# Waits reordered in the first pairs, heads, gates and branches of a hybrid decoder block, and 24 identity turns while x is loaded

## The chip, the core and the metric

One NeuronCore of a Trainium2 chip runs the whole program. The metric is the device time of one execution in microseconds (us), the median of three runs. Engines: TensorE (PE; its weight loads are listed apart as PEld), VectorE (DVE), ScalarE (ACT), GpSimd (POOL) and SyncE (SP), which issues most of the transfers.

## The reference

One decoder layer on 1024 tokens of 1024 channels, all in float32:

```python
h = rmsnorm(x, norm_g)
sb_q, sb_k, sb_v, sb_z, hg_q, hg_f, hg_i, hg_z, gate_logits = split(h @ w_in)
sb_o = sb_attention(sb_q, sb_k, sb_v)         # 8 heads of 128, stick-breaking weights
u_sb = (sb_o * silu(sb_z)) @ w_sb_proj
f = lb + (1 - lb) * sigmoid(hg_f)             # 8 heads, a decayed linear recurrence
hg_o = rmsnorm(hgrn2_chunked(silu(hg_q), 1 - f, log(f), hg_i), hg_norm_g)
u_hg = (hg_o * silu(hg_z)) @ w_hg_proj
gate_sb, gate_hg = split(sigmoid(gate_logits + b_gate))
return rmsnorm(x + (gate_sb * u_sb + gate_hg * u_hg) @ w_out, final_norm_g)
```

## The kernel before

Every float32 product is made of three matmuls: each operand is split into a high part (rounded by ScalarE) and a low part (raw minus high), and high x high, high x low and low x high are summed in a PSUM bank.

**Start.** x comes in eight tiles of 128 tokens. ScalarE sums their squares (`norm_tiles`), VectorE scales them (`scale_x`), TensorE turns them by a transpose against the identity (`turn_x`). The small vectors (`small_rows`: gains, biases) are turned by one more transpose (L1876) and copied by VectorE (L1209); ScalarE needs them for the first `a_hi`. The first two pairs of column panels, query and key, then value and z of head 0, are multiplied in four blocks each (`first_block`, L1895). In the second pair `SECOND_BLOCKS` gives the order of the blocks (tokens, panel) and the banks; `take_second` (ScalarE) copies each block out: panel 0 to `turn_in`, panel 1 to `z_out`. `differences(0)` (VectorE) subtracts neighbouring rows of `turn_in` into `v_diff`, which TensorE turns in `turn_values`.

**Pairs.** All further column panels of `w_in` are taken two at a time by seven products P1 to P7 of half-size blocks (Strassen's scheme, `project`, L1680). For each pair n, GpSimd and ScalarE prepare the weights: ScalarE writes `b_hi` (`split`), GpSimd sums raw blocks (`sum_t7`, `sum_t5`, `sum_t6`) and writes `b_lo`, in `SPLIT_ORDER`. The token operands of the seven products are made once, at the start; the last of them is that of P3: ScalarE's `sum_high(P3)`, then VectorE's `low_sum(P3)`, counted by `s_ready`. TensorE waits for `s_ready` of 4 before `second_half(0)`, the first work after the second pair. VectorE and ScalarE take the products out of PSUM (`take_u2`, `take_u3`, `take_c22`, `take_c12`, `take_c21`), and `product_waits` holds a later product until its bank is free.

**Heads.** Each head has four pairs. In a loop of seven rounds, `first_half` multiplies two pairs beside the recurrence of the head before (`take_level`: `grow` scales two tiles, `copy_predicated` places scores), and `second_half` the other two beside the attention of this head: `sigmoids` (ScalarE) makes `kappa` from the scores, `weigh` (VectorE scans) its running product, `turn` (TensorE, L1750) waits for it. `invert` (reciprocals of a quarter tile) and `normalize` end the recurrence of the head before; its result is stored by SP.

**Gates.** Eight more pairs make the gates; beside them VectorE multiplies and splits the attention results (`osb_multiply`, `osb_gate`, `osb_low`).

**Branches.** Eight panels of `w_sb_proj`, then eight of `w_hg_proj` (`branch_panel`, L1984), each with two halves b in banks 0 and 1. ScalarE and GpSimd split a panel's weights (`split_panel`, `panel_ready`), VectorE multiplies the banks by the gate (`gate_sb`, counted by `gated`) and splits the recurrence's results (`split_ohg`).

The order on every engine is the order in which the code is written; each engine waits on semaphores. The wait before the loop of heads is

```python
pe.wait_ge(block_taken, 5)
pe.wait_ge(s_ready, 4)
pe.wait_ge(const_made, CONSTANTS)
second_half(0)
```

## Time and profile before

| | |
|---|---|
| runs (3) | 1368.13, 1368.88, 1370.21 us; median 1368.88 |
| the profiled execution | 1370.41 us, of which its span is 1368.7 |
| TensorE busy | 1332.9 us (97%) |
| VectorE, GpSimd, ScalarE busy | 868.1, 705.0, 549.2 us |
| chain that ended last | TensorE 80%, VectorE 9%, issue 4%, GpSimd 3%, ScalarE 2% |

A row of the timeline gives the start in us from the span's begin, the duration, the engine, the line of the kernel, the operation with its tiles, and in brackets how long the engine sat idle before it and what it waited for. A matmul's row is longer than its share of the engine, since matmuls overlap: those with 512 columns start some 0.23 us apart. The granted clock is 1.00 at 2.4 GHz and 0.50 at 1.2 GHz.

### The profile page before, as it was taken

What the parts mean: (1) busy time and instruction counts of PE and PEld (TensorE: products, weight loads), DVE (VectorE), ACT (ScalarE), POOL (GpSimd) and SP (SyncE); (2) the same over time, 40 slices, a digit from 0 to 9 for tenths busy, and PEclk for the clock granted to TensorE, in tenths of its full rate; (3) what the DMA queues carried; (4) which work ended last, traced back from release to release, by engine and by line L of the source; (5) the groups of instructions that cost most, each with busy time, mean ns of one, the idle gap of its engine ahead of it and who ended that gap; (6) DMA issues with size and microseconds to landing.
All of it is one profiled execution on the core that took longest, in us unless ns stands there. A gap on an engine that the chain in (4) does not pass through costs nothing.

```text
span 1368.7 us, 22944 instructions
## 1 busy us (share of the span) xinstructions
PE 1332.9 (97%) x8369; PEld 1108.3 (81%) x8369; DVE 868.1 (63%) x1076; ACT 549.2 (40%) x899; POOL 705.0 (52%) x475
## 2 busy tenths in 40 slices
PE   7999999999999999999999999999999989999998
PEld 6888788788788888878878888887878878788886
DVE  5848767865865776786587577668553634645223
ACT  7653355245345335534535433553444421101121
POOL 5655655554664565555465456555688522223210
PEclk9999999999999999999999999999999999999999
DMA  5121111311112111121112111114452476333602
GB/s 185 31 77 63 32 62 33 93 62 32 63 58 66 63 32 62 40 86 62 32 64 76 48 64 32 62 52 136 168 201 93 150 247 193 123 92 124 206 25 100
DMA packets 128221, 119.41 MB, mean 87 GB/s; under 512 B 3920, under 2 KB 110464, under 8 KB 128128
## 3 DMA queue, kind: packets, MB, share of 16 engines
q1 hardware_dynamic: 118816, 92.81, 21.5%
q10 hardware_dynamic: 9312, 25.19, 5.3%
q8 instruction: 79, 1.29, 0.4%
q14 instruction: 14, 0.11, 0.0%
HBM read 88.63 MB, written 29.36 MB: 86 GB/s over the span
## 4 chain that ended last, share of the span: by engine, by line
PE 80%; DVE 9%; issue 4%; POOL 3%; ACT 2%; ACTq 1%; DMA 0%; DVEq 0%; POOLq 0%
PE banks L1680 43%; PE banks L1984 11%; PE banks L2006 6%; PE banks L1760 5%; PE banks L1738 3%; DVE scT L1446 3%; PE banks L1750 2%; PE banks L1819 1%; POOL b_sum L631 1%; POOL b_lo L631 1%; DVE hk L1173 1%; PE banks L1794 1%; PE banks L1895 1%; PE banks L1821 1%; PE banks L1814 1%
## 5 line engine op out<-in xcount | busy, mean ns | idle before, releaser
L1680 PE MATMUL banks<-a_hi,b_hi 128*128 128x512 f32 x1064 | 432.7, 407 | 5.7 <-DVE gate_out L1173 2.9
L1680 PE MATMUL banks<-a_hi,b_lo 128*128 128x512 f32 x1064 | 416.9, 392 | 0.0
L1680 PE MATMUL banks<-a_lo,b_hi 128*128 128x512 f32 x1064 | 415.7, 391 | 0.0
L631 POOL TENSOR_TENSOR b_lo<-w_raw,b_hi 128x512 fp32r<-128x512 f32 x106 | 161.3, 1531 | 239.0 <-ACT b_hi L733 239.0
L631 POOL TENSOR_TENSOR b_lo<-b_sum,b_hi 128x512 fp32r<-128x512 f32 x114 | 169.7, 1489 | 149.4 <-ACT b_hi L733 149.4
L1680 PEld LDWEIGHTS banks<-a_hi,b_hi 128*128 128x128 f32 x1064 | 200.2, 188 | 45.3 <-issue 4.6
L1680 PEld LDWEIGHTS banks<-a_hi,b_lo 128*128 128x128 f32 x1064 | 199.8, 188 | 44.1
L1680 PEld LDWEIGHTS banks<-a_lo,b_hi 128*128 128x128 f32 x1064 | 200.7, 189 | 35.9
L733 ACT ACTIVATE b_hi<-b_sum 128x512 fp32r<-128x512 f32 x114 | 71.9, 631 | 151.7 <-POOL b_sum L631 146.8
L717 POOL TENSOR_TENSOR w_lo<-w_raw,w_hi 128x1024 fp32r<-128x1024 f32 x20 | 54.9, 2748 | 141.4 <-ACT w_hi L733 141.4
L631 POOL TENSOR_TENSOR b_sum<-w_raw 128x512 f32<-128x512 f32 x68 | 102.1, 1502 | 0.0
L912 ACT ACTIVATE wT<-banks 128x512 f32<-128x512 f32 (+2 forms) x96 | 47.2, 492 | 115.8 <-PE banks L1750 100.1
L1310 DVE TENSOR_TENSOR_SCAN kappa<-kappa,spared 128x128 f32<-128x128 f32 x64 | 31.1, 496 | 86.7 <-ACT kappa L925 85.7
L733 ACT ACTIVATE w_hi<-w_raw 128x1024 fp32r<-128x1024 f32 x20 | 21.0, 1060 | 147.9 <-DVE y_sum L1173 85.4
L1760 PEld LDWEIGHTS banks<-wT,v_tok 128*128 128x128 f32 x576 | 74.1, 191 | 5.2
L1173 DVE TENSOR_TENSOR u<-banks,u 128x512 f32<-128x512 f32 x76 | 51.7, 680 | 41.8 <-ACT u L733 33.9
L1760 PE MATMUL banks<-wT,v_tok 128*128 128x128 f32 x576 | 74.5, 275 | 0.0
L733 ACT ACTIVATE b_hi<-t 128x512 fp32r<-128x512 f32 x38 | 24.0, 633 | 124.8 <-POOL t L631 124.8
L1173 DVE TENSOR_TENSOR hk<-hk,forget 128x512 f32<-128x512 f32 x56 | 73.2, 1308 | 0.0
L1315 DVE TENSOR_TENSOR_SCAN kappa<-kappa 128x128 f32<-128x128 f32 (+6 forms) x56 | 71.9, 1284 | 2.0
L631 POOL TENSOR_TENSOR b_lo<-t,b_hi 128x512 fp32r<-128x512 f32 x38 | 55.1, 1450 | 31.1 <-ACT b_hi L733 31.1
L733 ACT ACTIVATE b_hi<-w_raw 128x512 fp32r<-128x512 f32 x106 | 64.7, 630 | 4.1 <-DMA w_raw<-in_w_in 2.7
(217 smaller groups left out, 2549.9 us busy)
## 6 DMA issues: line engine op xcount, KB each, us to landing
w_raw<-in_w_in SPq DMA_DIRECT2D x72, 512.0 KB, 5.0
gate_d<-gate_out SPq DMA_DIRECT2D x16, 512.0 KB, 3.6
gate_in<-gate_d ACTq DMA_DIRECT2D x32, 256.0 KB, 2.8
x_tok<-in_x SPq DMA_DIRECT2D x8, 512.0 KB, 6.3
z_d<-z_out SPq DMA_DIRECT2D x8, 512.0 KB, 2.7
hz_d<-z_out SPq DMA_DIRECT2D x8, 512.0 KB, 2.7
osb_d<-o_sb SPq DMA_DIRECT2D x8, 512.0 KB, 6.4
ohg_d<-hq SPq DMA_DIRECT2D x8, 512.0 KB, 2.9
```

The source lines that it names most:

```text
L631: return nc.gpsimd.tensor_tensor(dst, a, b, op)
L717: nc.gpsimd.tensor_tensor(lo, w_raw[:, t % 2, :, :], hi.bitcast(F32), ALU.subtract).then_inc(panel_ready, 1)
L733: return nc.scalar.activation(dst, src, ACT.Copy)
L912: nc.scalar.activation(wT[:, first:first + n, :].rearrange("p t e -> p (t e)"), turned[:, 0:n * P], ACT.Identity, scale=-1.0, bias=1.0).th ...
L1173: return v.tensor_tensor(dst, a, b, op)
L1315: last = v.tensor_tensor_scan(others, others, others, kappa[j % 2][:, S - P:S - P + 1], ALU.mult, ALU.min)
L1446: v.reciprocal(quarter(scT, i), quarter(scT, i)).then_inc(recip_done, 1)
L1680: last = mm(bank, w[:, s, k, :], t[s][:, k, :], start=opens and k == 0 and z == 0, stop=k == QUAD - 1 and z == 2, skip_group_check=not opens)
L1738: last = mm(banks[:, bank + c, 0:m], tile(q, j), k[:, c * m:(c + 1) * m], start=z == 0, stop=z == 2)
L1760: last = mm(tile(attended, j % 4), v_tok[:, i, :], wT[:, i, :], start=i == 0, stop=i == j)
L1984: last = mm(pj[b], w[:, c, k, :], halfs(o[k], b), start=k == 0 and z == 0, stop=k == KT - 1 and z == 2)
L2006: last = mm(dst, tile(y[k], i), w[:, first:first + n, k, :], start=k == 0 and z == 0, stop=k == KT - 1 and z == 2)
```

## The change

Ahead of the first transposes TensorE turns the identity 24 times. VectorE scales the fourth tile of x before it copies the small vectors, no longer after. In the second pair both blocks of panel 0 come first, ScalarE takes them first, and `differences(0)` stands ahead of `low_sum(P3)`; ScalarE splits two weight blocks before it takes the third block. In a head, `take_c22` goes between `grow` and the placing of scores of level 3, and the last inversion with `normalize` goes behind the first two `weigh` and `take_u2`. In the gates, all but the first `osb_multiply` of a pair go behind `take_c22`. In the branches panel 0 runs tile by tile over both halves, panel 1 is split and the first recurrence result fetched earlier, the last `gate_sb(t, 0)` goes ahead of the last `split_ohg`, and the first panel of `w_hg_proj` waits for one split tile at a time.

```diff
--- before.py
+++ after.py
@@ -45,7 +45,7 @@
-SECOND_BLOCKS = {(1, 0): 4, (1, 1): 5, (0, 0): 6, (0, 1): 7}
+SECOND_BLOCKS = {(1, 0): 4, (0, 0): 5, (1, 1): 2, (0, 1): 3}
...
@@ -131,7 +131,7 @@
-        return {P2: PRODUCTS + 3, P3: PRODUCTS + 3, P4: 2 * PRODUCTS, P6: PRODUCTS}.get(s, 1)
+        return {P2: PRODUCTS + 2, P3: PRODUCTS + 2, P4: 2 * PRODUCTS, P6: PRODUCTS}.get(s, 1)
...
@@ -795,7 +795,7 @@
-                    act.wait_ge(product_done, PRODUCTS + 2)
+                    act.wait_ge(product_done, PRODUCTS + 3)
...
@@ -855,15 +855,15 @@
             take_second(1, 0, 1).then_inc(p1_copied, 2)
+            take_second(0, 0, 2).then_inc(first_taken, 2)
+            for t in SPLIT_ORDER[2:4]:
+                split(2, t)
             act.wait_ge(qk_split, 2)
-            take_second(1, 1, 2).then_inc(block_taken, 5)
+            take_second(1, 1, 3).then_inc(block_taken, 5)
...
             nc.scalar.activation(lb[:, :], lb_low, ACT.Sigmoid).then_inc(lb_step, 1)
-            for t in SPLIT_ORDER[2:4]:
-                split(2, t)
-            take_second(0, 0, 3).then_inc(first_taken, 2)
...
@@ -1117,16 +1117,19 @@
+            split_panel(1, w_hi[:, 1, :, :])
             fetch_gate(0)
+            fetch_ohg(0)
...
             act.wait_ge(product_done, PRODUCTS * N_PAIRS)
-            fetch_ohg(0)
...
                 need(act, panel_done, 2 * t)
-                split_panel(t + 1, w_hi[:, (t + 1) % 2, :, :])
+                if t > 0:
+                    split_panel(t + 1, w_hi[:, (t + 1) % 2, :, :])
...
@@ -1204,10 +1207,9 @@
-            scale_x(0, 3)
+            scale_x(0, 4)
...
             v.tensor_copy(small[:, :], xT_bank(KT - 1)[:, SMALL_AT:SMALL_AT + 6 * KT]).then_inc(small_ready, 1)
-            scale_x(3, 1)
...
@@ -1243,10 +1245,6 @@
             low_sum(P5, raw_s1, 3)
-            low_sum(P3, raw_s4, 4)
-            dve.wait_ge(lb_step, 2)
-            v.tensor_scalar(one_m_lb[:, :], lb[:, :], -1.0, 1.0, ALU.mult, ALU.add).then_inc(lb_step, 1)
-            dve.wait_ge(lb_step, 3)
...
@@ -1316,7 +1314,11 @@
             def differences(h):
-                dve.wait_ge(block_taken, 5 * (4 * h + 1) + 5)
+                if isinstance(h, int) and h == 0:
+                    dve.wait_ge(p1_copied, 2)
+                else:
+                    dve.wait_ge(block_taken, 5 * (4 * h + 1) + 5)
...
@@ -1403,11 +1405,13 @@
-            def take_level(a, u):
+            def take_level(a, u, between=None):
...
                 even, odd = grow(u)
+                if between is not None:
+                    between()
...
@@ -1461,8 +1465,9 @@
                 if attend:
-                    take_level(a, 3)
-                take_c22(pairs[0], n, h)
+                    take_level(a, 3, lambda: take_c22(pairs[0], n, h))
+                else:
+                    take_c22(pairs[0], n, h)
...
@@ -1490,16 +1495,17 @@
                 if attend:
-                    for i in range(1, 4):
-                        invert(a, i)
+                    invert(a, 1)
+                    invert(a, 2)
...
                 n = 4 * h + 2
-                if attended_before:
-                    normalize(h - 1)
...
                 take_u2(QF_PAIR, n)
+                if attended_before:
+                    invert(h - 1, 3)
+                    normalize(h - 1)
...
@@ -1525,7 +1531,10 @@
             differences(0)
-            dve.wait_ge(const_made, SPARED_MADE)
+            low_sum(P3, raw_s4, 4)
+            dve.wait_ge(lb_step, 2)
+            v.tensor_scalar(one_m_lb[:, :], lb[:, :], -1.0, 1.0, ALU.mult, ALU.add).then_inc(lb_step, 1)
+            dve.wait_ge(lb_step, 3)
...
@@ -1565,8 +1574,7 @@
             take_u3(n, n)
-            take_level(a, 3)
-            take_c22(GATE_PAIR, n)
+            take_level(a, 3, lambda: take_c22(GATE_PAIR, n))
...
@@ -1595,10 +1603,12 @@
                 if not last_pair:
-                    for e in OSB_TIMES_Z[g]:
-                        osb_multiply(e)
+                    osb_multiply(OSB_TIMES_Z[g][0])
...
                 take_c22(GATE_PAIR, n)
+                if not last_pair:
+                    for e in OSB_TIMES_Z[g][1:]:
+                        osb_multiply(e)
...
@@ -1623,9 +1633,9 @@
                     split_ohg(t - 1)
+                gate_sb(t, 0)
...
                     split_ohg(t)
-                gate_sb(t, 0)
...
@@ -1668,6 +1678,9 @@
+            for i in range(24):
+                nc.tensor.transpose(banks[:, KT - 1, i % 4 * P:(i % 4 + 1) * P], ident[:, :], ident[:, :])
...
@@ -1945,15 +1958,15 @@
                     pe.wait_ge(s3_made, QUAD)
-                if i == 1:
+                if i == 2:
                     pe.wait_ge(w_ready, 2 * PRODUCTS)
-                if i == 2:
...
-            pe.wait_ge(block_taken, 5)
+            pe.wait_ge(p1_copied, 2)
+            pe.wait_ge(first_taken, 2)
...
@@ -1967,32 +1980,43 @@
+            def branch_tile(b, c, k, hi, lo):
+                for z, (w, o) in enumerate(((w_hi, hi), (w_hi, lo), (w_lo, hi))):
+                    last = mm(pj[b], w[:, c, k, :], halfs(o[k], b), start=k == 0 and z == 0, stop=k == KT - 1 and z == 2,
+                              skip_group_check=True)
+                return last
...
                 for b in range(2):
-                    if isinstance(t, int) and t + first == 0:
-                        pe.wait_ge(block_taken, 5 * N_PAIRS - 4)
-                        if b == 1:
-                            pe.wait_ge(first_taken, N_PAIRS)
-                    else:
-                        pe.wait_ge(gated, 2 * t + (2 * first + b - 1))
+                    pe.wait_ge(gated, 2 * t + (2 * first + b - 1))
...
                         if by_tile and b == 0:
-                            pe.wait_ge(osb_split, max(OSB_ORDER.index(i) for i in range(k + 1)) + 1)
-                        for z, (w, o) in enumerate(((w_hi, hi), (w_hi, lo), (w_lo, hi))):
-                            last = mm(pj[b], w[:, c, k, :], halfs(o[k], b), start=k == 0 and z == 0, stop=k == KT - 1 and z == 2)
+                            pe.wait_ge(ohg_split, k + 1)
+                        last = branch_tile(b, c, k, hi, lo)
...
-            branch_panel(0, 0, 0, osb_hi, osb_lo, by_tile=True)
+            pe.wait_ge(panel_ready, 1)
+            pe.wait_ge(block_taken, 5 * N_PAIRS - 4)
+            pe.wait_ge(first_taken, N_PAIRS)
+            for k in range(KT):
+                pe.wait_ge(osb_split, max(OSB_ORDER.index(i) for i in range(k + 1)) + 1)
+                for b in range(2):
+                    last = branch_tile(b, 0, k, osb_hi, osb_lo)
+                    if k == KT - 1:
+                        last.then_inc(panel_done, 1)
...
                 branch_panel(2 * i + 3, 1, 0, osb_hi, osb_lo)
-            pe.wait_ge(ohg_split, KT)
-            with pe.Fori(0, KT // 2 - 1) as i:
-                branch_panel(2 * i, 0, KT, ohg_hi, ohg_lo)
-                branch_panel(2 * i + 1, 1, KT, ohg_hi, ohg_lo)
+            branch_panel(0, 0, KT, ohg_hi, ohg_lo, by_tile=True)
+            branch_panel(1, 1, KT, ohg_hi, ohg_lo)
+            with pe.Fori(0, KT // 2 - 2) as i:
+                branch_panel(2 * i + 2, 0, KT, ohg_hi, ohg_lo)
+                branch_panel(2 * i + 3, 1, KT, ohg_hi, ohg_lo)
...
```

Place 1: ScalarE in the second pair, from the split of weight block P7 on (`b_hi<-b_sum` first row). `t` is the sum for P6, `a_hi_54<-raw_a` is `sum_high(P3)`, `turn_in` and `z_out` are `take_second`. Before:

```order
L733 ACTIVATE b_hi<-b_sum 128x512 [waits product_done,raw_sum]
L733 ACTIVATE turn_in<-banks 128x512 [waits product_done]
L733 ACTIVATE z_out<-banks 128x512 [waits product_done,qk_split]
L733 ACTIVATE a_hi_54<-raw_a_127 128x2048 [waits product_done,s4_made]
L863 ACT_TABLE_LOAD
L863 ACTIVATE lb<-small 128x8 [waits lb_step]
L733 ACTIVATE b_hi<-t_75 128x512 [waits product_done,raw_sum]
L733 ACTIVATE b_hi<-b_sum 128x512 [waits product_done,raw_sum]
L733 ACTIVATE turn_in<-banks 128x512 [waits product_done]
L733 ACTIVATE b_hi<-w_raw 128x512 [waits product_done,w_loaded] x2
L733 ACTIVATE z_out<-banks 128x512 [waits product_done]
```

With the change:

```order
L733 ACTIVATE b_hi<-b_sum 128x512 [waits product_done,raw_sum]
L733 ACTIVATE turn_in<-banks 128x512 [waits product_done] x2
L733 ACTIVATE b_hi<-t_75 128x512 [waits product_done,raw_sum]
L733 ACTIVATE b_hi<-b_sum 128x512 [waits product_done,raw_sum]
L733 ACTIVATE z_out<-banks 128x512 [waits product_done,qk_split]
L733 ACTIVATE a_hi_54<-raw_a_127 128x2048 [waits product_done,s4_made]
L866 ACT_TABLE_LOAD
L866 ACTIVATE lb<-small 128x8 [waits lb_step]
L733 ACTIVATE b_hi<-w_raw 128x512 [waits product_done,w_loaded] x2
L733 ACTIVATE z_out<-banks 128x512 [waits product_done]
```

The splits of P6 (`b_hi<-t`) and P5, which wait for `raw_sum`, moved from behind `sum_high(P3)` and the table load to ahead of it.

Place 2: VectorE in a head of the loop, where `second_half` begins (`kappa` rows are `weigh`, `u` is `take_u2`, `hq<-hq,scT` is `normalize`). Before:

```order
L1446 RECIPROCAL scT<-scT 128x256 [waits rms_done] x3
L1173 TENSOR_TENSOR hq<-hq,scT 128x1024 [waits on_done,recip_done]
L1307 ISA
L1310 SCALAR_TENSOR_TENSOR kappa_95<-kappa_95,spared 128x128 [waits sig_done]
L1307 REGISTER_ALU
L1310 SCALAR_TENSOR_TENSOR kappa_96<-kappa_96,spared 128x128 [waits sig_done]
L1313 ISA
L1315 SCALAR_TENSOR_TENSOR kappa_96<-kappa_96 128x128 [waits own_done]
L1260 REGISTER_ALU
L1254 ISA [waits p1_copied]
L1173 TENSOR_TENSOR u_78<-banks,u_79 128x512 [waits product_done]
```

With the change:

```order
L1450 RECIPROCAL scT<-scT 128x256 [waits rms_done] x2
L1305 ISA
L1308 SCALAR_TENSOR_TENSOR kappa_95<-kappa_95,spared 128x128 [waits sig_done]
L1305 REGISTER_ALU
L1308 SCALAR_TENSOR_TENSOR kappa_96<-kappa_96,spared 128x128 [waits sig_done]
L1311 ISA
L1313 SCALAR_TENSOR_TENSOR kappa_96<-kappa_96 128x128 [waits own_done]
L1258 REGISTER_ALU
L1252 ISA [waits p1_copied]
L1176 TENSOR_TENSOR u_78<-banks,u_79 128x512 [waits product_done]
L1450 RECIPROCAL scT<-scT 128x256 [waits rms_done]
L1176 TENSOR_TENSOR hq<-hq,scT 128x1024 [waits on_done,recip_done]
```

One reciprocal and the normalization moved behind three scans and `take_u2`.

Place 3: ScalarE where the branches begin (`w_hi<-w_raw` is a panel's split). Before:

```order
L1036 ACTIVATE gate_out_131<-gate_out_131,small 128x1024 [waits block_taken]
L733 ACTIVATE osb_hi_139<-osb_raw_163 128x1024 [waits osb_gated]
L1118 DMA gate_in<-gate_d 128x512 [waits raw_sum] x2
L1036 ACTIVATE gate_out_130<-gate_out_130,small 128x512 [waits block_taken]
L1056 DMA ohg_raw_204<-ohg_d 128x1024 [waits product_done,gate_stored1,gate_stored0]
L1057 DMA z_in_212<-hz_d 128x1024
L1056 DMA ohg_raw_205<-ohg_d 128x1024
L1057 DMA z_in_213<-hz_d 128x1024
L733 ACTIVATE w_hi<-w_raw 128x1024 [waits panel_loaded1]
```

With the change:

```order
L1036 ACTIVATE gate_out_131<-gate_out_131,small 128x1024 [waits block_taken]
L733 ACTIVATE osb_hi_139<-osb_raw_163 128x1024 [waits osb_gated]
L733 ACTIVATE w_hi<-w_raw 128x1024 [waits panel_loaded1]
L1118 DMA gate_in<-gate_d 128x512 [waits raw_sum] x2
L1056 DMA ohg_raw_204<-ohg_d 128x1024
L1057 DMA z_in_212<-hz_d 128x1024
L1036 ACTIVATE gate_out_130<-gate_out_130,small 128x512 [waits block_taken]
L1056 DMA ohg_raw_205<-ohg_d 128x1024 [waits product_done,gate_stored1,gate_stored0]
L1057 DMA z_in_213<-hz_d 128x1024
```

The split of panel 1 moved from behind the fetches, which wait for the gates' stores, to ahead of them; the first fetch of a recurrence result moved ahead of the last gate.

## Rows read from the trace of the kernel before

**Rows 1.** The page's part 1: busy time, share of the span, instructions.
```profile
PE 1332.9 (97%) x8369; PEld 1108.3 (81%) x8369; DVE 868.1 (63%) x1076; ACT 549.2 (40%) x899; POOL 705.0 (52%) x475
```

**Rows 2.** TensorE's waits over the span: line <- releaser: us in total, times, longest.
```profile
PE banks L1750 <- DVE kappa L1310: 6.8, 7, 1.0
...
PE banks L1984 <- POOL w_lo L717: 3.4, 1, 3.4
...
PE banks L1680 <- DVE gate_out L1173: 2.9, 4, 1.8
...
PE banks L1680 <- DVE k_raw L1173: 2.8, 7, 0.4
...
PE banks L1724 <- DVE v_diff L1322: 1.5, 1, 1.5
...
PE banks L1984 <- DVE y_sum L1173: 1.2, 1, 1.2
...
PE banks L1984 <- DVE osb_lo L1173: 0.6, 1, 0.6
```

**Rows 3.** Stretches: from:to, length, TensorE's busy us (x), granted clock, DMA share, GB/s.
```profile
15.70:19.13 3.43, 2.92 (x7) 0.51 0.17 66
...
66.90:70.30 3.40, 1.87 (x10) 1.00 0.38 154
...
1104.57:1111.40 6.83, 5.79 (x14) 0.50 0.98 341
```

**Rows 4.** Timeline of the start: start, us, engine, line, operation [idle before <- releaser].
```profile
9.78 0.20 ACT L746 ACTIVATE rstd<-rstd 128x1 f32<-128x1 f32 x1
...
10.38 1.15 ACT L733 ACTIVATE first_b_hi<-w_raw 128x512 fp32r<-128x512 f32 x2 [0.40 <-DMA w_raw<-in_w_in]
...
12.51 0.21 DVE L1209 COPY small<-banks 128x48 f32<-128x48 f32 x1 [2.96 <-PE banks L1876]
...
12.82 1.38 DVE L1181 TENSOR_SCALAR x_tok<-x_tok,rstd 128x1024 f32<-128x1024 f32 x1
...
14.69 2.42 ACT L781 ACTIVATE a_hi<-banks,small 128x512 fp32r<-128x512 f32 x4 [3.15 <-PE banks L1673]
...
16.21 0.79 PE L1895 MATMUL banks<-a_hi,first_b_hi 128*128 128x512 f32 x1 [0.86 <-DVE a_lo L1185]
```

**Rows 5.** Timeline of the second pair's end, engine by engine.
```profile
45.49 2.28 DVE L1173 TENSOR_TENSOR a_lo<-raw_s,a_hi 128x2048 fp32r<-128x2048 f32 x1
...
57.34 1.91 ACT L733 ACTIVATE a_hi<-raw_a 128x2048 fp32r<-128x2048 f32 x1
...
61.29 3.22 POOL L631 TENSOR_TENSOR t<-w_raw,b_sum 128x512 f32<-128x512 f32 x1
...
64.55 0.63 ACT L733 ACTIVATE b_hi<-t 128x512 fp32r<-128x512 f32 x1 [3.77 <-POOL t L631]
...
65.54 0.39 PE L1680 MATMUL banks<-a_hi,b_hi 128*128 128x512 f32 x1
...
70.30 1.09 PE L1724 MATMUL banks<-ident,v_diff 128*128 128x128 f32 x8 [1.54 <-DVE v_diff L1322]
```

**Rows 6.** Timeline inside one head of the loop (VectorE and TensorE).
```profile
409.16 4.97 DVE L1446 RECIPROCAL scT<-scT 128x256 f32<-128x256 f32 x3
...
414.16 1.23 DVE L1173 TENSOR_TENSOR hq<-hq,scT 128x1024 f32<-128x1024 f32 x1
...
415.85 0.33 PE L1750 MATMUL banks<-ident,kappa 128*128 128x128 f32 x1 [0.97 <-DVE kappa L1310]
...
417.73 0.75 DVE L1315 TENSOR_TENSOR_SCAN kappa<-kappa 128x256 f32<-128x256 f32 x1
...
423.62 0.49 PE L1750 MATMUL banks<-ident,kappa 128*128 128x128 f32 x3
```

**Rows 7.** Timeline where the branches begin (ScalarE and GpSimd).
```profile
1102.02 1.06 ACT L733 ACTIVATE w_hi<-w_raw 128x1024 fp32r<-128x1024 f32 x1 [4.95 <-issue]
...
1103.22 2.34 POOL L717 TENSOR_TENSOR w_lo<-w_raw,w_hi 128x1024 fp32r<-128x1024 f32 x1 [15.80 <-ACT w_hi L733]
```

## Prediction

> **What bounds the kernel.** I read the page first. TensorE is busy in 1332.9 us of a span of 1368.7, 97% [rows 1], so the other engines' hours cost nothing by themselves: only what makes TensorE stand, or run at its lower clock, can be won, some 36 us in all, and part of that is the loading before and the storing after. Then I read TensorE's waits [rows 2]: seven waits for `kappa` (6.8 us), seven for `k_raw` (2.8), four for `gate_out` (2.9), one for the low part of a branch panel (3.4), one each for `v_diff` (1.5), `y_sum` (1.2) and `osb_lo` (0.6). The reader is to see that no single wait matters much and that nearly all of them are named by an edit. Third, the granted clock [rows 3]: it is 0.51 in the 3.4 us in which the first blocks begin, after TensorE had waited for x, and 0.50 for 6.8 us after the branch wait of 3.4 us; beside the `v_diff` wait of 1.5 us it stays at 1.00. Last come the timelines of the four places [rows 4 to 7].
>
> **Start.** The fourth tile of x could be scaled when its root is ready at 9.98, but VectorE stands first at the copy of the small vectors, which waits for TensorE's slow transposes until 12.51, and scales at 12.82 [rows 4]. With the order turned the tile is scaled at 10.2 and done between 11.0 and 11.6 (0.8 alone, an estimate from half of 1.38; 1.38 as the row has it). The 24 turns of the identity run while no tile is there. If they raise the clock, the three earlier tiles are turned as they come and the small vectors wait for nobody; ScalarE's first `a_hi` then follows its own weight split, which ends at 11.53, instead of starting at 14.69. That is 3.2 us, and the first block moves from 16.21 to 13.0. VectorE, ScalarE and GpSimd hang on this chain up to the second pair, so I shift everything there by 3.2. Bounds: 4.5 if the low clock of the first block is regained as well (it cost half of 2.9 busy us [rows 3]), which I don't take, since the last tiles of x come no earlier than ScalarE's sums; 1.5 if the identity turns leave the clock low and the transposes stay as slow as they are. **-3.2.**
>
> **Second pair.** Here I expect a loss. `v_diff` no longer holds TensorE, since panel 0 comes out first: the wait at 70.30 [rows 5] goes. But TensorE also waits for `s_ready` of 4, and its last part, `low_sum(P3)`, has moved back. It needs `sum_high(P3)`, which ScalarE now does only after the splits of P6 and P5, and that of P6 waits for GpSimd's sum `t`. In times of the trace before, without the shift: `t` took 3.22 from 61.29, because VectorE's operation on 2048 columns was in the way; the subtraction that now stands there has half the columns, and the 2048 take 2.28 alone [rows 5], so `t` ends about 1.1 earlier, at 63.4. Then ScalarE: two splits and one block copy, 0.63 each by the row and overlapped a little, 1.7; `sum_high(P3)` 1.91; VectorE's low part 2.28; handoffs, 0.1. That is 69.4, where TensorE is ready at 65.54: a wait of 3.9. From there to the turn of `v_diff` it has 3.2 us of work (65.54 to the begin of the 1.54 wait at 68.76), so the turn starts at 72.6 instead of 70.30, a loss of 2.3; with the sum's rounding I take 2.2. Bounds: a gain of 1.5 if `low_sum(P3)` came in time after all, a loss of 3.5 if GpSimd's `t` is not earlier. **+2.2.**
>
> **The clock there.** A wait of 3.9 us is longer than that of 3.4 after which the clock fell to 1.2 GHz, and far longer than that of 1.5 which left it at 2.4 GHz [rows 3]. I let it fall. The nearest rows price it: 3.4 us at the low clock cost 1.7 of work, the 6.8 us after the branch wait 3.4. I take 1.7, since the work behind the wait is dense; the bounds are 0 and 3.4. The Trainium skill, page "TensorE: Matmul & The Clock Gate", section "HAM oscillation — how this bites in real kernels", speaks against this edit: it says that a long wait between bursts of matmuls throttles the array again and that the restart is paid at each such wait. By that rule the sum is the one below; without it, 1.7 us less. **+1.7.**
>
> **Heads.** In each of the seven rounds three inversions (4.97) and the normalization (1.23) stand ahead of the first `weigh`, and the turn of `kappa` at 415.85 waits 0.97 for it [rows 6]. The last inversion (a third of 4.97, 1.7) and the normalization now come after two `weigh` and `take_u2`; the first `kappa` is ready 2.9 us earlier, and all seven waits go: -6.8 [rows 2]. What they now delay is the third `weigh`. As the work before it is the same, only in another order, it ends where it did, at 418.5, and the turn that reads it comes at 423.62 [rows 6], or 1 us earlier: some 4 us are left. SP's store of the normalized tile starts some 2 us later; the tile is written again only when this pair's products up to P2 are done, and two of them, 12 matmuls each, still stand between. In level 3 `take_c22` now goes ahead of the placing of scores, and the seven waits for `k_raw` of 0.4 go: -2.8 [rows 2]; the next level starts at the same moment. Bounds: nothing gained if a later turn takes over each wait, 9.6 and a little for the pipeline's refill if none does. **-9.6.**
>
> **Gates.** Of the four waits (2.9 [rows 2]) that of 1.8 is in a pair with a single `osb_multiply`, which still goes ahead of `take_c22`, so it stays. Of the other 1.1 I take 0.7, since one more pair has a single multiplication. **-0.7**, bounds 0 and 2.9.
>
> **Branches.** Panel 1 was split by ScalarE at 1102.02, after a wait for the gates' stores, and its low part by GpSimd from 1103.22, 2.34 long [rows 7]; TensorE stood 3.4. Now the split goes right behind the last `osb_hi`, earlier by the 4.95 that ScalarE stood idle before it at the least; then the low part, which ended at 1105.6, is there at 1100.6, and TensorE, which stood 3.4 until 1105.6, needs it at 1102.2. The wait goes, and with it the 6.8 us at half clock that follow [rows 3], which held 3.4 of lost work; so does the 0.6 for `osb_lo`, since panel 0 now needs its last tiles later. What comes instead: both halves of panel 0 end within 0.7 us, so panel 1 waits for `gate_sb(0, 0)`, 0.3 (a half ends three matmuls, about 0.7, ahead of the other, against 0.7 of VectorE and two handoffs). The first fetch, moved ahead, uses queue time that the last gate's store used before; the 1.6 us by which panel 1 is early cover that. **-7.1**, bounds -4 (the clock falls anyway) and -7.4.
>
> **Second branch.** `gate_sb(7, 0)` goes ahead of the last split, and the first panel waits tile by tile: the 1.2 for `y_sum` [rows 2] goes. **-1.2.**
>
> **Sum.** -3.2 + 2.2 + 1.7 - 9.6 - 0.7 - 7.1 - 1.2 = -17.9. The profiled execution took 1370.4 us, 1.7 over its span, and would take 1352.5; the median of the runs shown, 1368.88, is 1.5 lower, and I predict **1351.0**.
>
> **Rivals.** (1) The last low sum comes in time: for it speaks that GpSimd may not be held at all, against it that ScalarE works in order and has its 3.77 wait for `t` already in the rows [rows 5]. No wait, no low clock: 3.7 and 1.7 less, 1345.6. Chance 0.12. (2) The clock does worse: the identity turns don't raise it (1.7 less gained), and after the new wait it stays low as long as after the branch wait (1.7 more): 1354.4. For it speaks that it did so in the branch, against it that the turns are dense. Chance 0.17. (3) In the heads half of the waits return at later turns or at the bank of `take_c22`: 4.8 back, 1355.8. Against it stands the slack of 4 us. Chance 0.09. (4) Slower: the inversion and normalization, now between `take_u2` and the third `weigh`, hold the third turn in each of the seven rounds. To eat the whole gain, each round would have to lose 17.9 / 7 = 2.6, so that the two, 2.9 by their rows, would have to take the 4 us of slack and 2.6 on top, some 9.5 in all. At 3.5 lost per round it would be 1375. Chance 0.03. (5) The reordered waits are met by others just behind, and the result lies within 0.2%: 0.03.
>
> **How the numbers follow.** The forecast has 0.56. The range takes in rivals 1 and 2, and reaches as far as half of the waits coming back: 1345.5 to 1356.5. Below it would be the first rival with the full 4.5 at the start, above it rivals 4 and 5. A measurement of this kernel can tell a change of about 0.2%, 2.7 us, from none: faster 0.94, within 0.03, slower 0.03.
>
> **What would show it.** Right: TensorE's first block begins near 13.0; a wait of TensorE of 3 to 4 us for VectorE's `a_lo` just before the first product of the third pair, with a low clock behind it; no waits of L1750 for `kappa`; no wait for a panel's low part and a clock of 1.00 from there on; a wait of 1.8 left in the gates. Wrong: a first block at 15 or later, a wait of TensorE for `kappa` at another turn, a wait in the second pair under 1 us, or a new wait for `gate_in` or the recurrence's fetches in the branches.

## The result, and the profile after

The changed kernel takes 1359.51 us (median of 4 runs, 1358.94 to 1360.42), the kernel before 1368.51 beside it: a ratio of 0.993, 95% interval 0.9918 to 0.9942. It is faster, by about half of what was forecast: 1351.0 (1345.5 to 1356.5). The profiled execution took 1358.94 us, with a span of 1357.2 where before it was 1368.7.

TensorE passes the same points in both profiles, so the 11.5 us of the span can be shared out by stage. The points are the turn of `v_diff` in the first and the last head, the first matmul of each branch, and the end (us from the span's start):

| up to | before | after | change of the stage | forecast |
|---|---|---|---|---|
| turn of `v_diff`, head 0 | 70.30 | 71.50 | +1.2 | -3.2 + 2.2 + 1.7 = +0.7 |
| turn of `v_diff`, head 7 | 863.08 | 860.29 | -4.0 | -9.6 |
| first branch | 1090.24 | 1087.11 | -0.3 | -0.7 |
| second branch | 1186.76 | 1175.43 | -8.2 | -7.1 - 1.2 = -8.3 |
| end | 1368.7 | 1357.2 | -0.2 | 0 |

So the start, the second pair, the gates and the branches came out within half a microsecond, and 5.6 of the 6.4 that are missing in the span are missing in the seven rounds of heads. The other 2.1 between 1351.0 and 1359.5 lie between profile and median: the forecast took off 1.5, by which the profiled execution of before lay above the median of the runs then shown, while that of after lies 0.6 below its own median. So the medians differ by 9.0 where the spans differ by 11.5.

Part 1 of the page of after, to set beside [rows 1]: VectorE is busy 35 us longer with as many instructions, so its rows have become longer.

```profile
PE 1329.0 (98%) x8393; PEld 1108.9 (82%) x8393; DVE 903.1 (67%) x1076; ACT 549.4 (40%) x899; POOL 709.5 (52%) x475
```

TensorE's waits after, to set beside [rows 2] (line <- releaser: us in total, times, longest):

```profile
PE banks L1807 <- DVE hk L1176: 10.3, 8, 1.3
PE banks L1693 <- issue: 3.8, 1, 3.8
...
PE banks L1693 <- DVE gate_out L1176: 2.6, 2, 2.2
...
PE banks L1986 <- DVE y_sum L1176: 0.2, 1, 0.2
```

The reader is to see that `kappa`, `k_raw`, `w_lo`, `osb_lo` and `v_diff` are gone, as argued; that 3.8 us stand ahead of the third pair, as argued; and that the first row is new and the largest of all. L1807 is the product of level 5 in the recurrence, once in each round and once in the first gate pair, 1.3 us each time, and it waits for VectorE's multiplication of `hk`. No step of the prediction named it.

The clock, in a stretch of after (from:to, length, busy us of TensorE, its weight loads, VectorE, ScalarE and GpSimd, then granted clock, DMA share, GB/s): 0.51 in the 3.40 us behind the wait; up to TensorE's last matmul no other stretch is low, and that of 6.83 in the branches [rows 3] is gone.

```profile
66.90:70.30 3.40, 3.40 (x10) 2.82 (x10) 0.79 (x1) 0.49 (x2) 3.23 (x3) 0.51 0.38 154
```

The second pair's end after (timeline; start, duration, engine, line, operation, [idle before <- releaser]): ScalarE's `sum_high(P3)` at 62.31 stands behind the splits of P6 and P5, VectorE's low part follows at 64.24, and TensorE, done at 63.0, starts at 66.74.

```profile
60.77 0.63 ACT L733 ACTIVATE b_hi<-t 128x512 fp32r<-128x512 f32 x1 [6.15 <-POOL t L631]
...
62.31 1.90 ACT L733 ACTIVATE a_hi<-raw_a 128x2048 fp32r<-128x2048 f32 x1
...
64.24 2.29 DVE L1176 TENSOR_TENSOR a_lo<-raw_a,a_hi 128x2048 fp32r<-128x2048 f32 x1 [4.58 <-ACT a_hi L733]
...
66.74 0.67 PE L1693 MATMUL banks<-a_hi,b_hi 128*128 128x512 f32 x1 [3.76 <-issue]
...
71.50 1.04 PE L1737 MATMUL banks<-ident,v_diff 128*128 128x128 f32 x8
```

Now a round, from VectorE's `hk` of level 3 to the product of level 5: VectorE and TensorE, then GpSimd beside them. (The placing of a level's scores is the row of `COPY_PREDICATED`; `take_c22` is `k_raw`.) First before:

```profile
480.49 1.78 DVE L1173 TENSOR_TENSOR hk<-hk,forget 128x512 f32<-128x512 f32 x1
...
483.44 0.66 DVE L1173 TENSOR_TENSOR forget<-forget 128x128 f32<-128x128 f32 x1
...
485.70 1.77 DVE L1173 TENSOR_TENSOR hk<-hk,forget 128x512 f32<-128x512 f32 x1
...
488.66 0.51 DVE L1173 TENSOR_TENSOR forget<-forget 128x64 f32<-128x64 f32 x1
490.06 0.81 DVE L1173 TENSOR_TENSOR hq<-hq,forget 128x512 f32<-128x512 f32 x1 [0.89 <-PE banks L1800]
490.79 1.78 DVE L1173 TENSOR_TENSOR hk<-hk,forget 128x512 f32<-128x512 f32 x1
...
492.80 0.70 PE L1794 MATMUL banks<-hq,hk 128*32 128x32 f32 x32
...
489.00 1.31 POOL L631 TENSOR_TENSOR b_lo<-b_sum,b_hi 128x512 fp32r<-128x512 f32 x1
490.28 3.43 POOL L631 TENSOR_TENSOR b_lo<-w_raw,b_hi 128x512 fp32r<-128x512 f32 x2
```

Then after:

```profile
478.93 1.78 DVE L1176 TENSOR_TENSOR hk<-hk,forget 128x512 f32<-128x512 f32 x1
480.64 0.68 DVE L1176 TENSOR_TENSOR k_raw<-banks,u 128x512 f32<-128x512 f32 x1
481.24 1.22 DVE L1422 COPY_PREDICATED scT<-level_mask,banks 32x128 f32<-32x128 int32 x4
482.49 1.32 DVE L1176 TENSOR_TENSOR forget<-forget 128x128 f32<-128x128 f32 x1
483.85 1.66 DVE L1176 TENSOR_TENSOR hq<-hq,forget 128x512 f32<-128x512 f32 x1
485.43 0.68 DVE L1176 TENSOR_TENSOR hk<-hk,forget 128x512 f32<-128x512 f32 x1
...
487.42 1.23 DVE L1176 TENSOR_TENSOR forget<-forget 128x64 f32<-128x64 f32 x1
488.68 1.67 DVE L1176 TENSOR_TENSOR hq<-hq,forget 128x512 f32<-128x512 f32 x1
490.28 1.76 DVE L1176 TENSOR_TENSOR hk<-hk,forget 128x512 f32<-128x512 f32 x1
...
492.17 0.70 PE L1807 MATMUL banks<-hq,hk 128*32 128x32 f32 x32 [1.31 <-DVE hk L1176]
...
478.41 1.75 POOL L631 TENSOR_TENSOR b_sum<-w_raw 128x512 f32<-128x512 f32 x1
...
482.23 1.29 POOL L631 TENSOR_TENSOR b_sum<-w_raw 128x512 f32<-128x512 f32 x1
...
487.23 1.28 POOL L631 TENSOR_TENSOR b_lo<-b_sum,b_hi 128x512 fp32r<-128x512 f32 x1
488.48 3.01 POOL L631 TENSOR_TENSOR b_lo<-w_raw,b_hi 128x512 fp32r<-128x512 f32 x2
```

Before, `hk` of level 5 ended at 492.57 and TensorE multiplied at 492.80: 0.2 us of slack, which no row of waits shows. After, the same operations on the same tiles have other durations: `forget` takes 1.32 and 1.23 where it took 0.66 and 0.51, `hq` of level 5 1.67 for 0.81, and `hk` of level 4 0.68 for 1.77. The end of a GpSimd operation lies inside each of the two `forget` (483.52, 488.51), and VectorE's ends 0.29 and 0.14 behind it: VectorE stands until GpSimd is through. The Trainium skill, page "SBUF — State Buffer", section "SBUF: two separate sides", has this as an exclusive lock between a VectorE operation with two SBUF inputs and a GpSimd operation that reads SBUF, held for the whole instruction; the rows agree, also in that `k_raw`, which has one input in PSUM, keeps its 0.68 or 0.69 in both kernels, the one after partly beside GpSimd's operation of 480.99 to 482.28. The meetings themselves are not new (`hk` of all three levels took 1.77 or 1.78 before); what changed is which operations meet.

The 1.3 can be counted from the begin of level 3's `hk` (480.49 and 478.93). Its counterpart of level 5 ends 12.08 behind it before and 13.11 after: VectorE is 1.0 late. TensorE could multiply 12.31 behind it before and 11.93 after (492.17 less its wait of 1.31): freed of the waits for `k_raw`, it comes 0.4 earlier. Of the slack of 0.2 the handoff, 0.13, takes its part, so that 0.1 is left, and 1.0 + 0.4 - 0.1 is the wait.

Two causes offer themselves for the meeting: `take_c22`, which now stands 0.6 us ahead of the placing (T1), or the inversion and normalization, which moved VectorE's whole second half (T2). A third is that TensorE merely arrives earlier at a point with 0.2 of slack (T3).

### The profile page after: what moved, and what is told of

The parts are those of the page before. It is cut to its first block, busy times and chain, and to the rows that moved or that the text cites. A ratio compares the mean times of both kernels' runs of the same rounds, so it can differ in the third digit from the quotient of the medians.

```text
span 1357.2 us, 22985 instructions
## 1 busy us (share of the span) xinstructions
PE 1329.0 (98%) x8393; PEld 1108.9 (82%) x8393; DVE 903.1 (67%) x1076; ACT 549.4 (40%) x899; POOL 709.5 (52%) x475
## 4 chain that ended last, share of the span: by engine, by line
PE 82%; DVE 7%; issue 5%; POOL 2%; ACT 2%; DMA 1%; ACTq 0%; DVEq 0%; SPq 0%; POOLq 0%
PE banks L1693 44%; PE banks L1986 13%; PE banks L2030 7%; PE banks L1773 5%; PE banks L1751 4%; PE banks L1763 2%; DVE hk L1176 2%; DVE forget L1176 2%; DVE scT L1422 1%; PE banks L1832 1%; PE banks L1737 1%; PE banks L1807 1%; POOL b_lo L631 1%; POOL b_sum L631 1%; PE banks L1834 1%
## 5 line engine op out<-in xcount | busy, mean ns | idle before, releaser
L1313 DVE TENSOR_TENSOR_SCAN kappa<-kappa 128x128 f32<-128x128 f32 (+6 forms) x56 | 83.8, 1496 | 2.0
L1308 DVE TENSOR_TENSOR_SCAN kappa<-kappa,spared 128x128 f32<-128x128 f32 x64 | 44.0, 696 | 58.2 <-ACT kappa L925 58.2
L1176 DVE TENSOR_TENSOR hq<-hq,forget 128x512 f32<-128x512 f32 (+1 forms) x64 | 65.8, 1029 | 17.5 <-PE banks L1807 15.1
L1176 DVE TENSOR_TENSOR hk<-hk,forget 128x512 f32<-128x512 f32 x56 | 67.7, 1209 | 0.0
```

Of the source, the lines that this page charges most:

```text
L1176: return v.tensor_tensor(dst, a, b, op)
L1308: last = v.tensor_tensor_scan(own, own, spared[:, ::-1], 1.0, ALU.mult, ALU.max)
L1313: last = v.tensor_tensor_scan(others, others, others, kappa[j % 2][:, S - P:S - P + 1], ALU.mult, ALU.min)
```

## The experiments

A round's period is the time from the first to the last turn of `v_diff`, divided by seven: 113.25 before, 112.68 after. The kernel before had medians of 1367.4 to 1369.6 beside them, so each ratio is to its runs on the same chip.

| run | edit | median us | ratio to before, 95% | span | period |
|---|---|---|---|---|---|
| e1 | after, `take_c22` undone (rounds and first gate pair) | 1354.47 | 0.9909 (0.9887 to 0.9930) | 1350.4 | 111.76 |
| e2 | before + `take_c22` | 1376.41 | 1.0062 (1.0040 to 1.0084) | 1375.9 | 114.18 |
| e3 | before + inversion, normalization | 1361.31 | 0.9956 (0.9944 to 0.9969) | 1359.5 | 112.34 |
| e4 | after, `sum_high(P3)` early | 1354.14 | 0.9905 (0.9884 to 0.9926) | 1351.9 | 112.71 |
| e5 | after, `take_c22` inside `grow` | 1353.75 | 0.9887 (0.9870 to 0.9903) | 1351.8 | 111.74 |
| e6 | after, GpSimd narrow | 1349.87 | 0.9856 (0.9839 to 0.9872) | 1348.8 | 111.29 |
| e7 | e1 + e4 + gates | 1349.14 | 0.9847 (0.9831 to 0.9864) | 1349.1 | 111.84 |
| e8 | before + branches | 1362.22 | 0.9946 (0.9929 to 0.9963) | 1361.4 | 113.38 |
| e9 | after without identity turns | 1364.93 | 0.9967 (0.9953 to 0.9980) | 1360.6 | 112.95 |
| e10 | e4 + e5, first gate pair as in e1, other gates | 1348.43 | 0.9856 (0.9842 to 0.9871) | 1345.8 | 111.78 |
| e11 | before + identity turns | 1367.69 | 0.9997 (0.9989 to 1.0006) | 1367.2 | 112.80 |
| e12 | e4 + e5, first gate pair as in e1 | 1347.90 | 0.9854 (0.9836 to 0.9873) | 1346.2 | 111.79 |

**e1, undoing the move of `take_c22`.**

```diff
-                    take_level(a, 3, lambda: take_c22(pairs[0], n, h))
-                else:
-                    take_c22(pairs[0], n, h)
+                    take_level(a, 3)
+                take_c22(pairs[0], n, h)
...
-            take_level(a, 3, lambda: take_c22(GATE_PAIR, n))
+            take_level(a, 3)
+            take_c22(GATE_PAIR, n)
```

> The changed kernel with take_c22 back behind level 3, in the seven rounds and in the first gate pair. T1 (the moved take_c22 makes the new wait at the level-5 product, 10.3 us in 8): that wait goes and the seven waits for k_raw of 0.4 return, 1359.5 - 10.3 + 2.8 = 1352.0. T2 (the moved inversion and normalization make it, by shifting VectorE against GpSimd): the wait stays near 10 and 2.8 come on top, 1362.3. T3 (TensorE merely comes earlier, whatever wait was taken out before it): the wait falls by the 0.4 that TensorE comes later, 8 x 0.9 = 7.2 left, 1359.5 - 3.1 + 2.8 = 1359.2.

TensorE's waits of e1; there is no row for the level-5 product any more:

```profile
PE banks L1691 <- DVE k_raw L1176: 2.7, 7, 0.4
```

1354.47, 5.0 less than the changed kernel, and the span falls by 6.8: 8 x 1.3 come back and 7 x 0.4 go, which would be 7.6, and 0.4 is lost ahead of the rounds. That is nearest to T1, though its 1352.0 was 2.5 too low.

**e2, the move alone.** The same lines of the diff put into the kernel before.

> The kernel before with only take_c22 moved ahead of the placing of scores in level 3. T1: the k_raw waits (2.8) go, and a wait of TensorE at the level-5 product of about 1.3 in each of 8 rounds comes, 1368.5 - 2.8 + 10.3 = 1376.0. T2: no such wait, 1365.7. T3: TensorE comes 0.4 earlier against 0.2 of slack, 0.2 per round is lost again, 1367.1.

```profile
PE banks L1796 <- DVE hk L1173: 10.4, 8, 1.3
PE banks L1752 <- DVE kappa L1310: 6.8, 7, 1.0
```

1376.41: the kernel before becomes slower by 0.6% through this one edit, by a wait of the same size as in the changed kernel, with inversion and normalization where they were. T2 falls.

**e3, inversion and normalization alone.** The diff's lines with `invert` and `normalize`, put into the kernel before.

> The kernel before with only the last inversion and the normalization moved behind two weigh and take_u2. T1: the seven waits for kappa (6.8) go and nothing takes their place, 1361.7, k_raw still waited for, no wait at the level-5 product. T2: 6.8 won, some 10 lost at the level-5 product, 1371.9.

1361.31. Of the waits of the rounds for VectorE, TensorE's table shows no `kappa` and no level-5 product, only `k_raw` (2.7 in 7) as before. The term of 6.8 was right: the period falls by 0.91, 6.4 in seven rounds.

**e6, less of GpSimd.** Whether it is the meeting with GpSimd that makes VectorE late, and not VectorE's own order, which stays:

```diff
-                tt(part_of(b_lo, s), raw, part_of(b_hi, s).bitcast(F32), ALU.subtract).then_inc(w_ready, 1)
+                (part if s in (P1, P6, P2, P3) else tt)(part_of(b_lo, s), raw, ...).then_inc(w_ready, 1)
```

where `part` takes the first 64 of 512 columns in the loop; the sum `t` likewise. The other columns are left out, so this kernel does not compute the layer and serves for its rows alone.

> The changed kernel, but in the loop over pairs GpSimd's low parts of P1, P6, P2 and P3 and its sum for P6 are made for 64 of 512 columns only (the rest of those blocks is left out). If the level-5 wait comes from VectorE's operations standing behind whole operations of GpSimd: VectorE's rows of level 4 and 5 fall from 1.2 to 1.8 back to 0.5 to 0.7, the wait is gone in the seven rounds and 1.3 is left in the first gate pair, 1359.5 - 9.1 = 1350.4. If VectorE's own order makes it late, the wait stays and so does the time, 1359.5.

VectorE in e6, the same operations of levels 4 and 5, and GpSimd beside them:

```profile
482.10 0.28 DVE L1183 TENSOR_TENSOR forget<-forget 128x64 f32<-128x64 f32 x1
484.36 0.69 DVE L1183 TENSOR_TENSOR hq<-hq,forget 128x512 f32<-128x512 f32 x1 [1.99 <-PE banks L1820]
484.97 0.69 DVE L1183 TENSOR_TENSOR hk<-hk,forget 128x512 f32<-128x512 f32 x1
...
480.88 1.30 POOL L633 TENSOR_TENSOR b_lo<-b_sum,b_hi 128x512 fp32r<-128x512 f32 x1 [0.64 <-ACT b_hi L740]
482.14 0.41 POOL L633 TENSOR_TENSOR b_lo<-w_raw,b_hi 128x64 fp32r<-128x64 f32 x1
```

0.28 and 0.69 instead of 1.23 and 1.67, VectorE waits 1.99 for TensorE instead of the reverse, and the level-5 wait is left once, 1.1, in the first gate pair, where GpSimd's operations were not cut. 1349.87 against 1350.4: the order alone does not make VectorE late; the order and GpSimd's whole operations do.

**e5, another place.** `take_c22` between the two multiplications of `grow`:

```diff
                 tt(q_odd, q_odd, even.broadcast_to(...), ALU.mult).then_inc(grown, 1)
+                if between is not None:
+                    between()
                 tt(k_even, k_even, odd.broadcast_to(...), ALU.mult).then_inc(grown, 1)
```

> The changed kernel with take_c22 one operation earlier: between the two multiplications of grow in level 3. By the alternation of VectorE and GpSimd in the rows, take_c22 (which reads PSUM) runs while GpSimd's sum holds the second multiplication up anyway, and the chain after it is late by less: T1 with the alternation gives no k_raw wait and about 0.9 instead of 1.3 at the level-5 product, 1359.5 - 8 x 0.4 = 1356.3. If only the place before copy_predicated mattered, not the alternation, the wait stays at 1.3: 1359.5. T3 (TensorE merely early): 0.2 per round is left, 1359.5 - 8 x 1.1 = 1350.7.

```profile
PE banks L1807 <- DVE hk L1176: 3.2, 8, 1.2
...
476.37 1.76 POOL L631 TENSOR_TENSOR b_sum<-w_raw 128x512 f32<-128x512 f32 x1
...
477.60 0.69 DVE L1176 TENSOR_TENSOR k_raw<-banks,u 128x512 f32<-128x512 f32 x1 [0.63 <-PE banks L1693]
478.21 0.68 DVE L1176 TENSOR_TENSOR hk<-hk,forget 128x512 f32<-128x512 f32 x1
...
480.06 0.44 DVE L1176 TENSOR_TENSOR forget<-forget 128x128 f32<-128x128 f32 x1
```

1353.75, between the 1356.3 of the alternation and the 1350.7 of T3, with the period of e1: 0.4 for `k_raw` has been exchanged for 0.3 at level 5. Of the 3.2 us 1.2 are in the first gate pair, so each round keeps 0.3, not 0.9 as the alternation gave; that is close to T3's 0.2. `k_raw` is no longer waited for, and `hk` behind it takes 0.68 instead of 1.78, because GpSimd's sum ended (478.13) while `take_c22` ran (477.60 to 478.29). T3 is thus real but small: of 1.3 per round, 0.3 is TensorE's earlier arrival and 1.0 the place, as the count from the rows above has it (0.4 less 0.1 of slack, and 1.0).

**e4, the second pair.**

```diff
-            for t in SPLIT_ORDER[2:4]:
-                split(2, t)
             act.wait_ge(qk_split, 2)
             take_second(1, 1, 3).then_inc(block_taken, 5)
             sum_high(P3, raw_s4, s4_made)
...
+            for t in SPLIT_ORDER[2:4]:
+                split(2, t)
```

> The changed kernel with ScalarE's third block copy, sum_high(P3) and the table load back ahead of the splits of P6 and P5. If the order on ScalarE makes the 3.8 us wait before the third pair (T1): sum_high(P3) can start when the third block is done, 57.4, and end at 59.9; VectorE's low sum ends between 62.2 and 63.1, TensorE is ready at 62.8; the wait falls under 0.5, the clock stays at 1.00, 1359.5 - 3.5 - 1.7 = 1354.3. Rival: the split of P6, now behind the table load (61.4 instead of 60.8), or the low sum held by GpSimd's operation, puts a wait of 1 to 2 us there without the low clock, 1356.5. Second rival: the low clock comes anyway, 1356.

```profile
57.88 1.91 ACT L733 ACTIVATE a_hi<-raw_a 128x2048 fp32r<-128x2048 f32 x1
...
59.83 2.77 DVE L1176 TENSOR_TENSOR a_lo<-raw_a,a_hi 128x2048 fp32r<-128x2048 f32 x1 [0.48 <-ACT a_hi L733]
...
62.81 0.47 PE L1693 MATMUL banks<-a_hi,b_hi 128*128 128x512 f32 x1
```

TensorE goes on at 62.81 without a wait, the granted clock stays at 1.00, and the turn of `v_diff` comes at 65.96 instead of 71.50. That is 5.5 for one reordered pair of splits, of which 0.3 was there at the first block already (13.22 for 13.54): nearly the 3.8 of the wait and the 1.7 for the clock behind it, as the prediction had priced them. The change's order on ScalarE cost all of this, and its other edits in the second pair do without it.

**e8, the branches alone.** The diff's lines from `split_panel(1, ...)` on in the branches, put into the kernel before.

> The kernel before with only the edits of the branches. By the prediction's terms: the wait for the low part of panel 1 (3.4), the 3.4 of work lost at the low clock behind it, the 0.6 for osb_lo and the 1.2 for y_sum go, 0.3 comes: 1368.5 - 8.3 = 1360.2, the clock 1.00 throughout the branches. Rival: the clock falls without the wait too, 1363.6. Second rival: nothing shows, since what TensorE saves there it waits for in the output stage, 1368.

1362.22. The waits for `w_lo` and `osb_lo` are gone, that for `y_sum` is 0.2 instead of 1.2, no stretch of the branches is at the low clock, and the way from the first to the second branch takes 88.30 instead of 96.52, 8.2 less as in the changed kernel. The medians give 7.4 for it (1369.64 to 1362.22).

**e9 and e11, the identity turns.** e9 is the changed kernel without these lines, e11 the kernel before with nothing but them:

```diff
-            for i in range(24):
-                nc.tensor.transpose(banks[:, KT - 1, ...], ident[:, :], ident[:, :])
```

> The changed kernel without the 24 identity turns. If they raise the clock at the start (T1): the granted clock falls back to about 0.5 in the first transposes and blocks, the turns of x take twice as long and the first block begins at about 15 instead of 13.5; with 1.7 of work lost at the low clock the time is 1359.5 + 3 = 1362.5. Rival: VectorE's earlier scaling of the fourth tile alone brought the gain, the first block stays near 13.5, and the time within 1 of 1359.5. Second rival: what the start loses is taken out of the 3.8 us wait for the last low sum, which hangs on other engines: the first block is late but the time stays.

> The kernel before with only the 24 identity turns. Without them the changed kernel showed waits of TensorE that nothing in the profile ends (issue, 0.2 to 0.6 each, at the first product of a round's recurrence) and rounds longer by 0.26 us; with them none. If the turns take these away wherever they are added: no such wait in the seven rounds (1.2 in 5 before), and the period falls from 113.25 by some 0.3 to 0.4, 2 to 3 in all; the first block begins some 0.5 to 1 earlier than 16.2: 1368.5 - 3 = 1365.5. Rival: the waits hang on something else in the changed kernel, the turns alone are worth their part in the start only, 1368.

In e9 the first block begins at 14.05, not 15:

```profile
6.71 5.26 PE L1683 MATMUL banks<-ident,x_tok 128*128 128x128 f32 x24 [6.71 <-POOL level_mask L625]
...
14.05 0.50 PE L1905 MATMUL banks<-a_hi,first_b_hi 128*128 128x512 f32 x1 [0.86 <-DVE a_lo L1188]
```

24 turns of x take 5.26, 0.22 each, where the changed kernel turns 8 in 1.09, 0.14 each, after 24 turns of the identity in 4.67, 0.19 each: the first 24 turns are the slow ones, whatever they turn. The granted clock has no part in that or in the first block: it is 1.00 in both kernels through the turns and the first blocks. Nor is the 0.5 by which e9's first block is later clear of the spread. The eight profiles with the change's start (after, e1, e4 to e7, e10, e12) have the first block between 13.22 and 14.57, and e9 without the turns lies among them; the four with the start of before have it between 15.59 and 16.27, and e11 with the turns lies among these at 16.11. So VectorE's order brings the first block forward by some 2 us, and no effect of the turns on it is shown. None of the three expectations had this: 1364.93 is nearest to T1's time, with the first block nearer to the rival's. The turns have another effect, which nothing had foretold: e9 loses 3.4 of span, 1.5 up to the turn of `v_diff` (the clock is at 0.50 for 6.83 us there, from 66.10, instead of 3.40) and 1.9 in the rounds, whose period is 0.27 longer. In the medians it is 5.4; e9's profiled execution, 1362.35, is the fastest of its five. e11 shows the rounds' part too: its period is 112.80, 0.45 shorter than before, and the waits that nothing ends (1.2 in 5) are gone. But it begins its first block at 16.11 and gives back 1.2 in the gates (3.8 of waits for `gate_out` instead of 2.9) and 0.6 in the branches (4.0 at the panel's low part for 3.4), so that no difference is left that this measurement can tell. The expectation of 1365.5 was wrong, the rival right on the time and wrong on the rounds.

**e7, e10, e12: together.** e12 leaves the gates as the change has them, but for `take_c22` of the first gate pair, which is behind level 3 again in all three; e7 moves every `osb_multiply` behind `take_c22`:

```diff
-                if not last_pair:
-                    osb_multiply(OSB_TIMES_Z[g][0])
                 dve.wait_ge(gate_stored[1], 16 * g)
                 take_c22(GATE_PAIR, n)
                 if not last_pair:
-                    for e in OSB_TIMES_Z[g][1:]:
+                    for e in OSB_TIMES_Z[g]:
                         osb_multiply(e)
```

and e10 leaves only one `osb_gate` ahead of `take_c22`, the other behind it, and does every `osb_multiply` behind `take_c12`.

> The changed kernel with three edits: take_c22 behind level 3 again, sum_high(P3) ahead of the splits of P6 and P5, and in the gates all of osb_multiply behind take_c22. The three are in different stages, so their gains add: the first was 5.0 in its run (1359.5 to 1354.5), the second 5.4; the third takes one multiplication of 1.7 out of the wait of 2.2 and the 0.4 of the other pair, 2.1. 1359.5 - 5.0 - 5.4 - 2.1 = 1347.0. Rival: the gates' wait moves to a later take, 1349.1.

> Meant to beat both kernels: the changed kernel with sum_high(P3) ahead of the splits of P6 and P5, take_c22 of the seven rounds between the two multiplications of grow, take_c22 of the first gate pair behind level 3, and in the gates only one osb_gate between take_u2 and take_u3 and every osb_multiply behind take_c12. From the change: 5.4 for the second pair (its own run), 5.8 for the rounds (its own run), 2.0 of the gates' 2.6: 1359.5 - 13.2 = 1346.3, period of a round 111.7. Rival: the gates' wait only moves again to the take behind the moved multiplication, 1348.3. Second rival: with the third pair 5.5 earlier, VectorE and GpSimd meet otherwise in the rounds and the wait at level 5 is back at 1.3, 1352.

> As the kernel meant to beat both, but with the gates as the change has them: the changed kernel with sum_high(P3) ahead of the splits of P6 and P5, take_c22 of the rounds between the two multiplications of grow, and that of the first gate pair behind level 3. If the gates' new order gave nothing (its wait of 2.6 for gate_out became 2.2 for GpSimd's low parts): the same time within 1, 1348.4 + 0.4 = 1348.8, with the 2.6 for gate_out back. If the new order did give the 2.0 expected of it and something else took it: 1350.4.

TensorE's waits of e10 in the gates:

```profile
PE banks L1697 <- POOL b_lo L631: 2.2, 3, 1.3
PE banks L1811 <- DVE hk L1176: 2.1, 7, 0.3
...
PE banks L1697 <- DVE gate_out L1176: 0.5, 1, 0.5
```

e7 came to 1349.1, the rival's time. The gates' largest wait is 1.85 instead of 2.21, not 0.5: the two `osb_gate` ahead of `take_u3`, 3.56 us together, hold `take_c22` back, and not only the multiplication. The 0.4 of the other pair went, but the first gate pair, with `take_c22` behind level 3, waits 1.56 for `gate_out` and 0.7 at level 5 where it waited 1.25 for level 5 alone. In e10 `gate_out` is down to 0.5, and TensorE waits 2.2 for GpSimd's `b_lo` instead. At the largest of these waits, 1.33 at 1019.62, GpSimd is not late: its low part of `t` ends 13.3 us behind the begin of VectorE's first `u` of the pair (1006.28), where it ended 14.1 behind it in e12 (1004.68). TensorE, no longer held for `gate_out`, comes there 12.0 behind it: one wait uncovers the next. With the gates as the change has them (e12) the time is 1347.9, with 2.7 for `gate_out`. So in e10 the rival had the time right, and the new order of the gates gave nothing that the runs can tell. e7, e10 and e12 cannot be told apart (0.9847, 0.9856, 0.9854 of the kernel before); e12, with ScalarE's order in the second pair and the place of `take_c22` put otherwise, is the plainest of them and takes 11.6 us less than the changed kernel.

## Why the prediction was wrong

**Start**: first block at 13.54 where 13.0 was given, 2.7 for 3.2. The order of VectorE was argued rightly. The turns were not: "if they raise the clock" did not come true as a condition, since the clock was at 1.00 without them (e9) and, in other kernels, low at the start with them (below), and the first block is as early without them. That this profile came within 0.5 is in part luck: over the eight profiles with the change's start the first block is at 14.0 in the mean, 2 us ahead of those with the start of before.

**Second pair and the clock there**: right in mechanism and size. A wait of 3.8 for 3.9, at the named place, behind ScalarE's splits; the clock fell for 3.4 us; 5.2 behind the first block came back when the order alone was undone (e4).

**Heads**: the step that failed. The 6.8 for `kappa` went as argued (e3). The 2.8 for `k_raw` went too, but the sentence "the next level starts at the same moment" was false. It counted VectorE's work, which is indeed the same in another order, and left out when GpSimd works: with the placing 0.6 later, `forget` behind it meets GpSimd's sum, `hq` of level 5 meets another operation and takes 0.9 more, and `hk` of level 5 ends 1.0 late, while TensorE comes 0.4 early against a slack of 0.1. The prediction had priced such a meeting in the second pair, where it says of `t` that VectorE's operation "was in the way", and put it at nothing in the heads. Measured for the move of `take_c22`: instead of -2.8 in the heads, +6.5 net in seven rounds (by the periods of e1 and of e2 alike; 9.1 lost and 2.8 won by the waits). The identity turns, for which nothing was booked in the rounds, gave 3.2 back there by e11's period (7 x 0.45) and 1.9 by e9's (7 x 0.27): -6.8 - 2.8 + 9.1 and one of these is -3.7 or -2.4, against -4.0 measured.

Rival 3 had "half of the waits return at later turns or at the bank of `take_c22`", 1355.8 and 0.09: right that a wait returns, wrong on its place and its size, since 1.3 came for 0.4. What spoke against it, 4 us of slack, was slack at the turns of `kappa` and not at level 5, for which the prediction shows no row. My bound for the moved step, "nothing gained if a later turn takes over each wait", was no bound: a moved operation can cost more than the wait that it removes.

**Gates**: -0.3 for -0.7. With `take_c22` undone (e1) the stage takes 1.1 less than before, so that the step that failed in the heads cost 0.8 here too, in the first gate pair; the wait that was to stay at 1.8 came to 2.2. **Branches**: -8.2 for -8.3 with the second branch; the low clock there, 3.4 of it, went with the wait, and e8 shows the part by itself. One `y_sum` wait of 0.2 is left.

## What to carry to other kernels

Before an operation is moved ahead of others on VectorE, look not only at the wait that it ends but at the next two or three places where TensorE arrives just in time, which no table of waits shows (0.2 us here), and lay GpSimd's operations beside VectorE's. Two rows of the same tiles that differ twofold within one trace (0.68 and 1.78 for `hk`) are a sign that the two engines meet; an operation with an input in PSUM can be put where the other would stand anyway (e5). Where an edit's parts lie in different stages, the times at which TensorE passes the same matmul give the account of each part from one profile.
